# Other start bytes for the buffers that matmuls read, and routing ahead of the first expert's low parts on VectorE

## The chip, the cores and the metric

The kernel runs on one core of a Trainium2 chip, batch 1, 256 tokens, model width 1024, all tensors float32. The metric is the device time of one execution in microseconds (us). Five engines work side by side, each with its own instruction order: PE (TensorE; the profile lists its weight loads as PEld), DVE (VectorE), ACT (ScalarE), POOL (GpSimd) and SP (SyncE, which only issues DMA transfers here). They meet at semaphores.

## The reference: what is computed

Two layers. Layer 0 mixes tokens with a recurrence (RWKV-7) and attention to 256 memory tokens, then runs a dense feed-forward of 2816 hidden columns. Layer 1 uses stick-breaking attention, the same memory attention, and a mixture of 8 experts, of which each token takes two. The parts that matter here:

```python
def swiglu(x, w_gate_up, w_down):
    gate, up = jnp.split(x @ w_gate_up, 2, axis=-1)
    return (jax.nn.silu(gate) * up) @ w_down

def moe_swiglu(x, w_router, w_gate_up, w_down):
    logits = _f32(x @ w_router)
    top_logits, top_idx = lax.top_k(logits, TOP_K)
    top_w = jax.nn.softmax(top_logits, axis=-1)
    combine = jnp.sum(jax.nn.one_hot(top_idx, N_EXPERTS, dtype=jnp.float32) * top_w[..., None], axis=-2).astype(x.dtype)
    y = jnp.zeros_like(x)
    for e in range(N_EXPERTS):
        y = y + combine[..., e:e + 1] * swiglu(x, w_gate_up[e], w_down[e])
    return y

for l in range(2):
    ...
    x = layer_norm(DEEPNORM_ALPHA * x + mix, ln[l, 0], ln[l, 1])
    ff = swiglu(...) if l % 2 == 0 else moe_swiglu(...)
    x = layer_norm(DEEPNORM_ALPHA * x + ff, ln[l, 2], ln[l, 3])
```

## The kernel before

**Precision and products.** Each float32 operand is split into a high part (rounded by ACT to the matmul type fp32r) and a low part (the rest, subtracted by DVE). `product` (line 746) is three matmuls into one PSUM bank: high x high, high x low, low x high. In `mm(out, lhsT, rhs)` the `lhsT` is the stationary operand, loaded into the array by a weight load ahead of each matmul, and the `rhs` is the moving operand that streams through. In names of the profile the moving operand stands first: `bank<-exp_w_hi,gathered_hi` streams 512 columns of an expert's weights through 128 columns of gathered rows.

**Weights.** SP loads pieces into RAW, ACT writes their high part, DVE their low part, PE uses both; `lo_done` tells PE and SP that a low part is there, `piece_used` tells ACT that a place is free again.

**Slabs.** 33 slabs of 256 columns each (`a_slab`, line 769; `operand_hi` and `operand_lo`, called TH and TL, lines 151 and 152) make the projections of x. In 18 of the 29 slabs on x the weights are stationary and the operand moves; in the other 11, and in the 22 gate-and-up tiles of the dense feed-forward, the operand is stationary and the weights move. The first four slabs work on the memory tokens instead (`mem_hi`, `mem_lo`, lines 217 and 218): slabs 0 and 2 move the operand, slabs 1 and 3 hold it stationary. Every one of these is 48 matmuls of 256 columns. The down half of a feed-forward tile is 12 matmuls of 512 columns with `ffn_ht` stationary (line 269).

**Experts.** A pass per expert, a loop of seven and one more. First up to 128 token rows are gathered by matmuls with the dispatch matrix (`gather`, line 1340: uses 4 and 5 for the high halves, 6 and 7 for the low ones; `gather_slots`, line 1355), copied by ACT into `gathered_hi` and by DVE into `gathered_lo` (lines 288 and 289). Then 11 tiles of hidden columns follow: 24 matmuls with `gathered` stationary and 512 weight columns moving, two transposes of the tile before, and 12 matmuls with `exp_ht` stationary (line 305). `scatter` adds the rows of the expert before (8 matmuls with `dispatch_t` stationary and `out` moving). The weights of an expert come in 33 pieces; four places (`MPIECES`) hold high and low parts, so ACT and DVE work at most four pieces ahead (`AHEAD`).

**Before the first expert.** DVE's order is written by hand (line 2343 on): low part of the first piece, routing (top two, softmax, ranks, dispatch matrix), the low half of x (`operand_lo`, 2048 columns), low part of piece 1, the two `gathered_lo` copies, low parts of pieces 2 and 3, and a table of passes for experts with over 128 tokens. PE in the meantime waits for the routing with `kept_warm` (line 753): matmuls of constants into a bank that nobody reads, 384 columns each; the trace records two matmuls for each call.

**Where buffers lie.** `Region` hands out bytes of a partition in 32-byte steps. The built program puts RAW at byte 16,512, which is 129 x 128.

Of the kernel before, what the change touches and what calls it, by code (L numbers as in the profile page):

```python
# [116 lines left out]
def program(nc, x, mem, a_w_in_first, a_mu_first, a_vec, a_w_up, a_a_up, a_g_up, a_r_k, b_w_in,  # L117
            w_kv_shared, mem_kv, w_o, ln, ffn_gate_up, ffn_down, router, exp_gate_up, exp_down, out):
    with ExitStack() as ctx:
# [3 lines left out]
        base = nc.sbuf_base  # L123
        end = nc.sbuf_usable_end
        ctx.enter_context(nc.sbuf_tensor("arena", [P, (end - base) // 4 - 16], F32))
        base = (base + 31) // 32 * 32

        class Region:


            def __init__(self, at, limit):
                self.at, self.limit = at, limit

            def __call__(self, name, shape, dt=F32):
                n = 4
                for s in shape[1:]:
                    n *= s
                t = nc.alloc_sbuf_tensor_at(name, shape, dt, offset=self.at)
                self.at += (n + 31) // 32 * 32
                assert self.at <= self.limit, (name, self.at - self.limit)  # L140
                return t


        main = Region(base, end - 64)
# [3 lines left out]

        X = main("x_tok", [P, NT, D])
        th_at = main.at  # L150
        TH = main("operand_hi", [P, KT, T], F32R)
        TL = main("operand_lo", [P, KT, T], F32R)
        gb_at = main.at
        GB = main("ln_rows", [P, 2, D])
        ID = main("ident", [P, P])
# [26 lines left out]
        BM = main("mid", [P, 2, TILES, NT])  # L182
        WM = main("w_mid", [P, TILES])
        SC = main("state_scale", [P, TILES])
        mk_at = main.at
        MK = main("mem_keys", [P, 2, 2, T])
        MVA = main("mem_values", [P, 2, NT, T])
# [148 lines left out]
        bank = [ctx.enter_context(nc.psum_tensor(f"bank{b}", [P, 512], F32)) for b in range(8)]  # L336
# [224 lines left out]
        def w_o_bank(a):  # L561
            return bank[3 if a == 17 else a % 2]
# [17 lines left out]
        def ring_bank(r):  # L580
            return bank[5 + r % 2]

        def ring_count(p, r):


            n = sum(w == RING[r] for w in RING[:r + 1])
            if RING[r] == "act":
                return ring_act, p * RING_ACT + (RING_ACT0 + n)
            return ring_dve, p * RING_DVE + (RING_DVE0 + n)
# [5 lines left out]
        AHEAD = MPIECES  # L595
# [26 lines left out]

        XH = TH[:, :, :].rearrange("p k t -> p (k t)")
        XL = TL[:, :, :].rearrange("p k t -> p (k t)")

# [116 lines left out]
        def _(pe):  # L742
# [3 lines left out]
            def product(out, lh, ll, rh, rl, start, stop):  # L746


                mm(out, lh, rh, start, False)
                mm(out, lh, rl, False, False)  # L750
                return mm(out, ll, rh, False, stop)
# [17 lines left out]
            def a_slab(a, channels, oh, ol, before=None):  # L769

                s = slabs[A_IDX[a]]
                if a >= 2:

                    if A_KIND[a - 2] != "dve":
                        pe.wait_ge(a_act, A_ACT[a - 2])
                    if A_KIND[a - 2] != "act":
                        pe.wait_ge(a_dve, A_DVE[a - 2])
                for pc in range(2):
                    q = s.first + pc
                    pe.wait_ge(lo_done, q + 1)  # L780
                    wh = WH[:, q % PIECES, :].rearrange("p (k c) -> p k c", k=4)
                    wl = WL[:, q % PIECES, :].rearrange("p (k c) -> p k c", k=4)
                    for kk in range(4):
                        k = 4 * pc + kk
                        if before:
                            before(k)
                        for m in range(2):
                            o = bank[a % 2][:, T * m:T * m + T]
                            cut = slice(P * m, P * m + P)
                            first = k == 0 and m == 0  # L790
                            if channels:
                                last = product(o, wh[:, kk, cut], wl[:, kk, cut], oh[:, k, :], ol[:, k, :],
                                               first, k == KT - 1)
                            else:
                                last = product(o, oh[:, k, cut], ol[:, k, cut], wh[:, kk, :], wl[:, kk, :],
                                               first, k == KT - 1)
                    last.then_inc(piece_used, 1)

            def columns_split(name):

                def before(k):
                    if k % 2 == 0:
                        wait_emptied(pe, name, k // 2)
                return before
# [84 lines left out]
            for a in range(4, 16):  # L889
                if a < 15:  # L890
                    a_slab(a, True, TH, TL, columns_split("tr1") if a == 4 else None)
                if 5 <= a <= 7:
# [213 lines left out]
            def joined(a, ks):  # L1106
# [8 lines left out]
                for k in ks:  # L1115
# [4 lines left out]
                    for m in range(NT):  # L1120
                        cut = slice(P * m, P * m + P)
                        last = product(w_o_bank(a)[:, T * m:T * m + T], TH[:, k, cut], TL[:, k, cut], wh[:, k % 4, :],
                                       wl[:, k % 4, :], k == (6 if a == 15 else 0) and m == 0, False)
# [69 lines left out]
            joined(17, (5,)).then_inc(piece_used, 1)  # L1193
            a_slab(18, False, TH, TL)

# [23 lines left out]
            for f in range(FT + 1):  # L1219
# [5 lines left out]
                for pc in range(2):  # L1225
                    if f < FT:
# [4 lines left out]
                        for kk in range(4):  # L1231
# [3 lines left out]
                            for t in range(NT):  # L1235
                                cut = slice(P * t, P * t + P)
                                last = product(bank[f % 2][:, T * t:T * t + T], TH[:, k, cut], TL[:, k, cut],
                                               wh[:, kk, :], wl[:, kk, :], k == 0 and t == 0, k == KT - 1)
# [28 lines left out]
            for a in range(19, 29):  # L1267
                a_slab(a, a not in (23, 24, 25), TH, TL, columns_split("tr3") if a == 19 else None)
                if a == MEM1:
# [70 lines left out]
            def gather(p, uses):  # L1340

                for r in uses:
                    if p is NONE_BEFORE and r == 6:
                        pe.wait_ge(x2_split, 1)
                    src = XH if r < 6 else XL
                    if r >= 6 or p is not NONE_BEFORE:
                        pe.wait_ge(*ring_count(p, r - 2))
                    b = ring_bank(r)
                    for d in range(4):
                        for t in range(NT):  # L1350
                            at = D * t + P * (4 * (r % 2) + d)
                            last = mm(b[:, P * d:P * d + P], src[:, at:at + P], DI[:, t, :], d == 0 and t == 0, t == NT - 1)
                    last.then_inc(ring2_ready, 1)

            def gather_slots(p):

                pe.wait_ge(*ring_count(p, 6))
                for t in range(NT):
                    last = nc.tensor.transpose(ring_bank(8)[:, P * t:P * t + P], DI[:, t, :].bitcast(F32), ID[:, :])
                last.then_inc(ring2_ready, 1)  # L1360
                pe.wait_ge(*ring_count(p, 7))
                for t in range(NT):
                    last = mm(ring_bank(9)[:, 0:1], DI[:, t, :].bitcast(F32), CPC[:, t:t + 1], t == 0, t == NT - 1)
                last.then_inc(ring2_ready, 1)
# [63 lines left out]
            pe.wait_ge(x2_hi, 1)  # L1428
            pe.wait_ge(disp_ready, 3)
            gather(NONE_BEFORE, (4, 5, 6, 7))  # L1430
            gather_slots(NONE_BEFORE)
            with pe.Fori(0, EXPERTS - 1) as p:
                expert(p)
# [19 lines left out]
        def _(act):  # L1453
# [196 lines left out]
            def outputs(g):  # L1650
                act.wait_ge(sol_mm, SOL_N * g + 5)
                if g < 3:
                    if g == 0:
                        act.wait_ge(state_zero, 1)
                    for n in range(2):
                        i = 2 * g + n
                        for hd, rows in enumerate(HALVES):
                            nc.scalar.activation(S0[rows, i, hd, :], bank[6][rows, 4 * HD + HD * n:5 * HD + HD * n], ACT.Identity,
                                                 scale=SC[rows, i:i + 1])
                copy(y_of(g), bank[6][:, 0:4 * HD]).then_inc(sol_act, 1)  # L1660
# [231 lines left out]
        def _(dve):  # L1892
# [92 lines left out]
            def products(i):  # L1985
# [8 lines left out]
                chain(v.tensor_tensor(chunks(BT[:, i, :]), chunks(BT[:, i, :]), AR[:, i, :, 0, :], ALU.mult))  # L1994
                chain(v.tensor_tensor(SC[:, i:i + 1], EW[:, i % 2, 0, P:P + 1], WM[:, i:i + 1], ALU.mult))
                settle()
# [337 lines left out]
            def lo_parts(p, first, end):  # L2334

                for r in range(first, end):
                    m, pc = pass_pieces[r]
                    dve.wait_ge(hi_done, p * PP + (NF + r + 1))
                    at = MSLOT * MOE_SLOT[m] + MPIECE * pc
                    v.tensor_tensor(MWL[:, RING_AT[r], :], RAW[:, at:at + MPIECE], MWH[:, RING_AT[r], :].bitcast(F32),  # L2340
                                    ALU.subtract).then_inc(lo_done, 1)

            lo_parts(0, 0, 1)
            dve.wait_ge(logits_t_ready, 1)
            v.tensor_copy(LGT[:, :], bank[0][0:EXPERTS, 0:T]).then_inc(logits_t_copied, 1)
            dve.wait_ge(logits_ready, 1)
# [102 lines left out]
                    gathered(p)  # L2449
                    follow(lambda: lo_parts(p + 1, 1, AHEAD))  # L2450

            lo_parts(0, 1, 2)
            gathered(NONE_BEFORE)
            lo_parts(0, 2, AHEAD)

            chain(v.tensor_tensor_scan(POS[:, :], ONE[:, 0:8], OVR[:, :], 0.0, ALU.mult, ALU.add))
            chain(v.memset(NUM[:, :], 0.0))
# [211 lines left out]
```

## Time and profile before

| | |
|---|---|
| median of 3 runs | 1446.64 us (1446.46 to 1446.95) |
| the profiled execution | 1446.53 us |
| span of its trace | 1444.8 us |
| PE busy | 1403.4 us, 97% of the span |
| DVE busy | 1074.4 us, 74% |
| ACT busy | 858.6 us, 59% |
| mean granted TensorE clock | 0.991 |

The busy time of PE counts a matmul from its start to a modelled end, and the next one starts before that end. So the cost of a matmul inside a dense stretch is read from starts: the distance from one start to the next. Dense stretches are counted here from the start of one matmul to that of a later one, divided by the number of steps between. Starts are given in hundredths of a microsecond.

### The profile page before, as it was taken

How to read it: one execution, taken by the hardware profiler on the slowest of the kernel's cores; microseconds unless marked ns; L12 is line 12 of the kernel's file. 1: busy time of each engine (PE TensorE's matmuls, PEld its weight loads, DVE VectorE, ACT ScalarE, POOL GpSimd, SP SyncE). 2: the span in 40 equal slices, each digit the busy share in tenths (PEclk: the TensorE clock that was granted, in tenths of full speed). 3: DMA queues.
4: the chain of work that ended last, by engine and by line, in shares of the span. 5: the costliest groups of instructions: out<-in, count | busy, mean ns of one | idle time of the engine just before them, and what ended most of it. 6: DMA issues, size and time to landing. Idle time of an engine off the chain costs nothing.

```text
span 1444.8 us, 22324 instructions
## 1 busy us (share of the span) xinstructions
PE 1403.4 (97%) x8327; PEld 1183.4 (82%) x8327; DVE 1074.4 (74%) x1233; ACT 858.6 (59%) x993; POOL 89.7 (6%) x126
## 2 busy tenths in 40 slices
PE   7999999999999999999999999999999999999995
PEld 7887788899998986878888888888888888888884
DVE  4477766655555643488888888898898888888887
ACT  4554444344443447257777777777767777777772
POOL 1353021000000003000000000000000000000000
PEclk9999999999999999999999999999999999999998
DMA  9430025765543420659899999999999999999991
GB/s 307 149 122 29 2 64 159 218 215 179 175 132 117 163 71 0 226 183 358 286 367 367 310 366 367 311 366 337 338 366 310 367 366 310 366 366 310 366 363 61
DMA packets 293712, 355.20 MB, mean 246 GB/s; under 512 B 7116, under 2 KB 266250, under 8 KB 293642
## 3 DMA queue, kind: packets, MB, share of 16 engines
q1 hardware_dynamic: 293642, 354.25, 73.4%
q8 instruction: 46, 0.75, 0.2%
q14 instruction: 24, 0.20, 0.0%
HBM read 353.17 MB, written 1.05 MB: 245 GB/s over the span
## 4 chain that ended last, share of the span: by engine, by line
PE 92%; DVE 5%; ACT 1%; issue 1%; DMA 0%; POOL 0%; SPq 0%; DVEq 0%
PE bank L744 90%; PE bank L1401 1%; PE bank L765 0%; DVE x_tok L2253 0%; DVE operand_lo L1917 0%; DVE bn L2235 0%; DVE inverse L2110 0%; DMA ln_rows<-in_mem 0%; DVE products L2107 0%; PE bank L1247 0%; DVE w_lo L1912 0%; PE bank L873 0%; DVE exp_w_lo L2340 0%; DVE x_tok L2258 0%; ACT operand_hi L1455 0%
## 5 line engine op out<-in xcount | busy, mean ns | idle before, releaser
L2340 DVE TENSOR_TENSOR exp_w_lo<-raw,exp_w_hi 128x2048 fp32r<-128x2048 f32 x264 | 599.8, 2289 | 74.2 <-ACT exp_w_hi L1455 73.0
L1455 ACT ACTIVATE exp_w_hi<-raw 128x2048 fp32r<-128x2048 f32 x264 | 498.7, 1911 | 18.9 <-PE bank L744 18.9
L744 PE MATMUL bank<-exp_w_hi,gathered_hi 128*128 128x512 f32 x704 | 286.8, 407 | 0.0
L744 PE MATMUL bank<-exp_w_lo,gathered_hi 128*128 128x512 f32 x704 | 279.0, 396 | 0.0
L744 PE MATMUL bank<-exp_w_hi,gathered_lo 128*128 128x512 f32 x704 | 278.5, 396 | 0.0
L1912 DVE TENSOR_TENSOR w_lo<-raw,w_hi 128x1024 fp32r<-128x1024 f32 x132 | 157.5, 1228 | 55.9 <-ACT w_hi L1455 55.5
L744 PEld LDWEIGHTS bank<-exp_w_hi,gathered_lo 128*128 128x128 f32 x704 | 132.6, 188 | 32.4
L744 PEld LDWEIGHTS bank<-exp_w_lo,gathered_hi 128*128 128x128 f32 x704 | 133.2, 189 | 28.2
L744 PEld LDWEIGHTS bank<-exp_w_hi,gathered_hi 128*128 128x128 f32 x704 | 132.8, 189 | 28.1
L744 PE MATMUL bank<-w_hi,operand_hi 128*128 128x256 f32 x528 | 152.0, 288 | 2.9 <-DVE x_tok L2228 1.6
L744 PE MATMUL bank<-w_lo,operand_hi 128*128 128x256 f32 x528 | 149.1, 282 | 0.0
L744 PE MATMUL bank<-w_hi,operand_lo 128*128 128x256 f32 x528 | 149.1, 282 | 0.0
L1455 ACT ACTIVATE w_hi<-raw 128x1024 fp32r<-128x1024 f32 x132 | 133.5, 1054 | 24.1 <-PE bank L744 22.8
L744 PE MATMUL bank<-exp_w_hi,exp_ht_hi 128*128 128x512 f32 x352 | 137.6, 391 | 0.9 <-DVE exp_ht_lo L1917 0.9
L744 PE MATMUL bank<-exp_w_hi,exp_ht_lo 128*128 128x512 f32 x352 | 137.5, 391 | 0.0
L744 PE MATMUL bank<-exp_w_lo,exp_ht_hi 128*128 128x512 f32 x352 | 137.0, 389 | 0.0
L1455 ACT ACTIVATE exp_ht_hi<-bank 128x256 fp32r<-128x256 f32 x88 | 33.8, 385 | 121.4 <-PE bank L1401 121.4
L744 PEld LDWEIGHTS bank<-w_hi,operand_hi 128*128 128x128 f32 x528 | 100.7, 191 | 6.4 <-DVE x_tok L2228 1.8
L744 PEld LDWEIGHTS bank<-w_lo,operand_hi 128*128 128x128 f32 x528 | 100.9, 191 | 0.9
L744 PEld LDWEIGHTS bank<-w_hi,operand_lo 128*128 128x128 f32 x528 | 100.8, 191 | 0.0
L744 PE MATMUL bank<-operand_hi,w_hi 128*128 128x256 f32 x288 | 83.8, 291 | 0.2 <-DVE operand_lo L1917 0.2
L744 PE MATMUL bank<-operand_hi,w_lo 128*128 128x256 f32 x288 | 82.2, 285 | 0.0
(344 smaller groups left out, 1952.8 us busy)
## 6 DMA issues: line engine op xcount, KB each, us to landing
raw<-in_exp_gate_up SPq DMA_DIRECT2D x176, 1024.0 KB, 9.4
raw<-in_exp_down SPq DMA_DIRECT2D x88, 1024.0 KB, 11.5
raw<-in_ffn_gate_up SPq DMA_DIRECT2D x44, 512.0 KB, 5.3
raw<-in_a_w_in_first SPq DMA_DIRECT2D x11, 1024.0 KB, 5.4
raw<-in_ffn_down SPq DMA_DIRECT2D x22, 512.0 KB, 6.2
raw<-in_w_o SPq DMA_DIRECT2D x8, 1024.0 KB, 5.1
raw<-in_w_kv_shared SPq DMA_DIRECT2D x6, 1024.0 KB, 4.9
raw<-in_mem_kv SPq DMA_DIRECT2D x4, 1024.0 KB, 10.3
```

The source lines that it names most:

```text
L744: return nc.tensor.matmul(out, lhsT, rhs, start=start, stop=stop, skip_group_check=True)
L1401: last = nc.tensor.transpose(bank[4 + 3 * ((j - 1) % 2)][:, P * q:P * q + P], EH[:, P * q:P * q + P], ID[:, :])
L1455: return nc.scalar.activation(out, in_, ACT.Copy)
L1912: v.tensor_tensor(WL[:, q % PIECES, :], RAW[:, at:at + PIECE], WH[:, q % PIECES, :].bitcast(F32), ALU.subtract).then_inc(lo_done, 1)
L2340: v.tensor_tensor(MWL[:, RING_AT[r], :], RAW[:, at:at + MPIECE], MWH[:, RING_AT[r], :].bitcast(F32), ALU.subtract).then_inc(lo_done, 1)
```

## The change

The diff has four parts. The arena's base is rounded up to 128 bytes instead of 32. `at_line` lets a region move on to a given byte within a line of 128. It is called ahead of `operand_hi` with 64, ahead of `ln_rows` with 0, and ahead of `mem_keys` with 0. On DVE the low part of piece 0 no longer stands ahead of the routing; it takes the place that piece 1 had, ahead of the `gathered_lo` copies, and piece 1 moves behind them. On PE one more `kept_warm` of three matmuls stands between the first `gather` and the first `gather_slots`.

```diff
-        base = (base + 31) // 32 * 32
+        base = (base + 127) // 128 * 128
...
+            def at_line(self, bytes_in=0):
+                self.at += (bytes_in - self.at) % 128
...
         th_at = main.at
+        main.at_line(64)
         TH = main("operand_hi", [P, KT, T], F32R)
         TL = main("operand_lo", [P, KT, T], F32R)
+        main.at_line()
         gb_at = main.at
...
         SC = main("state_scale", [P, TILES])
+        main.at_line()
         mk_at = main.at
         MK = main("mem_keys", [P, 2, 2, T])
...
             gather(NONE_BEFORE, (4, 5, 6, 7))
+            kept_warm(bank[4], 3)
             gather_slots(NONE_BEFORE)
...
-            lo_parts(0, 0, 1)
             dve.wait_ge(logits_t_ready, 1)
...
-            lo_parts(0, 1, 2)
+            lo_parts(0, 0, 1)
             gathered(NONE_BEFORE)
-            lo_parts(0, 2, AHEAD)
+            lo_parts(0, 1, AHEAD)
```

Start of the buffers within a line of 128 bytes, as the two built programs have them:

| buffer | before | after |
|---|---|---|
| `raw`, `w_hi`, `w_lo`, `exp_w_hi`, `exp_w_lo`, `exp_ht_hi`, `exp_ht_lo`, `x_tok` | 0 | 0 |
| `mem_hi`, `mem_lo` | 64 | 64 |
| `operand_hi`, `operand_lo` | 0 | 64 |
| `ln_rows`, `ident` and the other constants | 0 | 0 |
| `mem_keys`, `mem_values`, `ffn_ht_hi`, `ffn_ht_lo` | 96 | 0 |
| `gathered_hi`, `gathered_lo`, `dispatch`, `dispatch_t`, `out_hi`, `out_lo` | 96 | 0 |

All slices that matmuls take of these are whole multiples of 512 bytes behind the start. RAW stays at byte 16,512, so the first line of the diff moves nothing.

DVE ahead of the first expert, before (`logits_t` opens the routing; `operand_lo` here is the low half of x that is gathered):

```order
L2340 TENSOR_TENSOR exp_w_lo<-raw,exp_w_hi 128x2048
L2345 COPY logits_t<-bank 8x256
...
L1917 TENSOR_TENSOR operand_lo<-x_tok,operand_hi 128x2048
L2340 TENSOR_TENSOR exp_w_lo<-raw,exp_w_hi 128x2048
L2406 CAST gathered_lo<-bank 128x512 x2
L2340 TENSOR_TENSOR exp_w_lo<-raw,exp_w_hi 128x2048 x2
L2456 SCALAR_TENSOR_TENSOR over_position<-ones,over 128x8
```

DVE at the same place now:

```order
L2351 COPY logits_t<-bank 8x256
L2353 COPY logits<-bank 128x16
...
L1924 TENSOR_TENSOR operand_lo<-x_tok,operand_hi 128x2048
L2347 TENSOR_TENSOR exp_w_lo<-raw,exp_w_hi 128x2048
L2412 CAST gathered_lo<-bank 128x512 x2
L2347 TENSOR_TENSOR exp_w_lo<-raw,exp_w_hi 128x2048 x3
L2462 SCALAR_TENSOR_TENSOR over_position<-ones,over 128x8
```

One low part stood ahead of the routing and none does now; one stands ahead of the two copies in both, and three instead of two behind them.

PE between the first gather and the first expert, before:

```order
L744 MATMUL bank<-mask_upto_after_upto,ones 128x384 x2
L744 MATMUL bank<-dispatch,operand_hi 128x128 x16
L744 MATMUL bank<-dispatch,operand_lo 128x128 x16
L1359 MATMUL bank<-ident,dispatch 128x128 x2
L744 MATMUL bank<-combine_of_slot_tok,dispatch 128x1 x2
```

PE at the same place now:

```order
L750 MATMUL bank<-mask_upto_after_upto,ones 128x384 x2
L750 MATMUL bank<-dispatch,operand_hi 128x128 x16
L750 MATMUL bank<-dispatch,operand_lo 128x128 x16
L750 MATMUL bank<-mask_upto_after_upto,ones 128x384 x3
L1365 MATMUL bank<-ident,dispatch 128x128 x2
L750 MATMUL bank<-combine_of_slot_tok,dispatch 128x1 x2
```

Three matmuls of constants stand behind the gather; nothing else on PE moves, and the orders of ACT, POOL and SP are the same.

## Rows read from the trace of the kernel before

**Rows 1.** The page, part 4: the chain that ended last, shares by engine
```profile
PE 92%; DVE 5%; ACT 1%; issue 1%; DMA 0%; POOL 0%; SPq 0%; DVEq 0%
```

**Rows 2.** Timeline of PE, one expert pass: start us, us, engine, line, operation, out<-moving,stationary
```profile
931.49 0.40 PE L744 MATMUL bank<-exp_w_lo,gathered_hi 128*128 128x512 f32 x1
...
939.43 0.39 PE L744 MATMUL bank<-exp_w_hi,gathered_lo 128*128 128x512 f32 x1
...
987.24 0.39 PE L744 MATMUL bank<-exp_w_hi,exp_ht_hi 128*128 128x512 f32 x1
...
989.73 0.40 PE L744 MATMUL bank<-exp_w_hi,exp_ht_lo 128*128 128x512 f32 x1
989.97 0.39 PE L744 MATMUL bank<-exp_w_hi,gathered_hi 128*128 128x512 f32 x1
```

**Rows 3.** Timeline of PE in the dense feed-forward: gate and up, then down
```profile
407.39 0.28 PE L744 MATMUL bank<-w_lo,operand_hi 128*128 128x256 f32 x1
...
410.13 0.39 PE L744 MATMUL bank<-w_hi,ffn_ht_hi 128*128 128x512 f32 x1
...
412.70 0.40 PE L744 MATMUL bank<-w_hi,ffn_ht_lo 128*128 128x512 f32 x1
```

**Rows 4.** Timeline of PE: three slabs on the memory operand, then slabs on x
```profile
22.13 0.28 PE L744 MATMUL bank<-w_hi,mem_hi 128*128 128x256 f32 x1
...
27.79 0.28 PE L744 MATMUL bank<-mem_hi,w_hi 128*128 128x256 f32 x1
...
33.44 0.28 PE L744 MATMUL bank<-w_hi,mem_hi 128*128 128x256 f32 x1
...
38.78 0.28 PE L744 MATMUL bank<-w_hi,mem_lo 128*128 128x256 f32 x1
...
44.01 0.28 PE L744 MATMUL bank<-operand_hi,w_hi 128*128 128x256 f32 x1
...
49.89 0.28 PE L744 MATMUL bank<-operand_lo,w_hi 128*128 128x256 f32 x1
```

**Rows 5.** Groups of PE by form: names, shapes, xcount | busy us, mean ns of one
```profile
L744 PE MATMUL bank<-exp_w_hi,gathered_hi 128*128 128x512 f32 x704 | 286.8, 407 | 0.0
...
L744 PE MATMUL bank<-w_hi,operand_hi 128*128 128x256 f32 x528 | 152.0, 288 | 2.9 <-DVE x_tok L2228 1.6 <-DVE operand_lo L1917 0.9 <-DVE y_norm_chan L2143 0.3
...
L744 PE MATMUL bank<-exp_w_hi,exp_ht_hi 128*128 128x512 f32 x352 | 137.6, 391 | 0.9 <-DVE exp_ht_lo L1917 0.9
```

**Rows 6.** Stretches: us, busy PE PEld DVE ACT POOL (xcount), PEclk, DMA share, GB/s
```profile
624.00:627.20 3.20, 2.34 (x18) 2.06 (x18) 3.20 (x4) 3.20 (x3) 0.00 (x0) 1.00 0.00 0
627.20:634.00 6.80, 6.64 (x18) 5.32 (x18) 6.72 (x30) 2.69 (x4) 0.00 (x0) 0.50 1.01 325
980.00:1000.00 20.00, 20.00 (x90) 16.22 (x90) 17.56 (x13) 14.82 (x12) 0.00 (x0) 1.00 1.08 364
```

**Rows 7.** Timeline of PE from the routing to the first expert, idle in brackets
```profile
614.71 1.45 PE L744 MATMUL bank<-mask_upto_after_upto,ones 128*128 128x384 f32 x4
616.87 0.29 PE L1327 MATMUL bank<-ident,logits_t 8*128 8x8 f32 x2 [0.71 <-DVE logits_t L2345]
...
626.87 0.44 PE L1359 MATMUL bank<-ident,dispatch 128*128 128x128 f32 x2 [0.80 <-DVE gathered_lo L2406]
...
628.34 0.77 PE L744 MATMUL bank<-exp_w_hi,gathered_hi 128*128 128x512 f32 x1
...
639.42 0.38 PE L1401 MATMUL bank<-ident,exp_h 128*128 128x128 f32 x2
```

**Rows 8.** Timeline of DVE: the first low part; then two in a later pass
```profile
614.27 2.23 DVE L2340 TENSOR_TENSOR exp_w_lo<-raw,exp_w_hi 128x2048 fp32r<-128x2048 f32 x1
...
946.78 4.48 DVE L2340 TENSOR_TENSOR exp_w_lo<-raw,exp_w_hi 128x2048 fp32r<-128x2048 f32 x2
```

**Rows 9.** Timeline of PE where the first of those two low parts is used
```profile
949.26 0.48 PE L744 MATMUL bank<-exp_w_hi,gathered_hi 128*128 128x512 f32 x1
```

**Rows 10.** Who waited for whom, 640 to 1430 us: us in total, times, longest us
```profile
ACT exp_w_hi L1455 <- PE bank L744: 18.9, 24, 1.5
```

## The prediction

> **What bounds the kernel now.** I read the chain of waits first: PE alone carries 92% of it [rows 1], so a nanosecond off a PE matmul counts, unless a stretch is fed by another engine. Next come starts in dense stretches, since the page's durations overlap. In an expert pass the gate and up matmuls run from 931.49 to 939.43 in 34 steps, 233.5 ns each; the down matmuls of the same 512 columns take 226.4 ns a step (987.24 to 989.73, 11 steps), or 227.5 counted to the next group (989.97, 12 steps) [rows 2]. The grouped durations agree: 407 ns against 391 [rows 5]. What differs is the stationary operand: `gathered` starts 96 bytes behind a line, `exp_ht` on one; the moving weights lie on a line in both. That it is not gate-and-up against down is shown by the dense feed-forward: its down matmuls hold `ffn_ht` stationary, 96 bytes behind a line, and take 233.6 ns (410.13 to 412.70, 11 steps) [rows 3].
>
> At 256 columns the trace has starts of 0 and 64. The slabs on x move an operand that starts on a line: 120.0 ns (44.01 to 49.89, 49 steps). The memory operand starts at 64: slab 2 moves it at 117.7 ns (27.79 to 33.44, 48 steps); slabs 1 and 3 hold it stationary at 117.9 (22.13 to 27.79, 48 steps) and 113.6 (33.44 to 38.78, 47 steps) [rows 4]. With the operand stationary on a line the feed-forward has 119.1 ns (407.39 to 410.13, 23 steps) [rows 3]. So starting 64 bytes apart from the weights is a little better than starting alike, and 96 is worst.
>
> Last, the clock: from 627.2 to 634.0 us its granted share is 0.50, the lower level of 1.2 GHz, after a stretch in which PE was busy 2.34 of 3.20 us with small matmuls and waits [rows 6]. The first expert starts inside it: its 36 gate and up matmuls take 11.08 us (628.34 to 639.42) [rows 7], against 36 x 233.5 ns = 8.4 us in a later pass.
>
> **The change, part by part.** All sums are made against the profiled execution's 1446.53 us (span 1444.8 us, 1.7 us around it, which stays); the median is 0.1 us higher.
>
> *Base.* RAW's byte was a multiple of 128 already: nothing.
>
> *`gathered`, 96 to 0.* 704 matmuls in each of three forms [rows 5], 2112. They should take what `exp_ht` takes; I take 227.0, between the two ways of counting [rows 2]. 2112 x 6.5 ns = 13.7 us. Bounds: nothing, if the start was not the cause, and 2112 x 13 = 27.5 us, if they fell as far below 226.4 as slab 3 lies below 120.0; `exp_ht` is the nearest row, same width, same start.
>
> *`ffn_ht`, 96 to 0.* 22 tiles x 12 = 264 matmuls, 233.6 to 227.0: 1.7 us. *Scatter, both operands from 96 to 0*: 72 matmuls of 512 columns at the same 6.5 ns, 0.5 us, bounded by nothing and twice that.
>
> *`operand`, 0 to 64, stationary.* 528 x 3 = 1584 matmuls [rows 5], 119.1 ns now. The memory slabs gave 117.9 once and 113.6 once with just this layout; I take their mean, 115.8: 1584 x 3.3 = 5.2 us. Bounds: 1584 x 1.2 ns = 1.9 us and 1584 x 5.5 ns = 8.7 us. *Moving*: 18 slabs x 48 = 864 matmuls, 120.0 to 117.7: 2.0 us; bounds nothing and 864 x 6.4 ns = 5.5 us.
>
> Against all these terms speaks a rule of the Trainium skill ("TensorE: Matmul & The Clock Gate", Part 2, step by step): PE reads the streaming operand and the weights through two independent SBUF ports, so loading the next weights takes nothing from the running matmul; and "SBUF — State Buffer", Specifications (TRN2), puts the cacheline at 16 bytes, of which 0, 64 and 96 are all multiples. By both, no start would be better than another. The trace disagrees, 233.5 against 226.4 ns for one shape; it is kept as a rival below.
>
> *Are these stretches PE's alone?* Mid-pass DVE is busy 17.56 of 20 us and ACT 14.82 [rows 6], and ACT waits for a place that PE must free, not for data [rows 10]. So the loads are ahead of ACT. DMA shows a share of 1.08 at 364 GB/s there [rows 6], no rest: a faster PE (24 x 6.5 ns a tile, 2% of it) has to come out of that lead. I take it to last through a pass; that it doesn't is the third rival. DVE is closest at the start of a pass: two low parts take 4.48 us from 946.78, so the first ends near 949.02 [rows 8], and PE uses it at 949.26 [rows 9]: 0.24 us of room. DVE's work there hangs on the end of tile 0; PE's 36 gate and up matmuls in between shorten by 0.23 us, so the room is gone. I charge 0.1 us for each of eight passes, 0.8 us; bounds nothing and 0.25 x 8 = 2 us.
>
> *Routing first.* Without the low part (2.23 us from 614.27 [rows 8]) DVE can copy the logits as soon as PE has them. PE's two warm calls, four records of 0.32 us from 614.71, end at 616.0, and its transposes now start at 616.87 after 0.71 us of idling [rows 7]: the routing comes 0.87 us earlier, no more, because the warm matmuls stand in front. DVE keeps one low part ahead of the copies, so they come 0.87 us earlier too.
>
> *Warm matmuls behind the gather.* Three calls, six records of 0.32 us, 1.93 us. The gather ended 0.80 us ahead of 626.87 [rows 7], at 626.07; now at 625.2, so the warm matmuls end near 627.1 and the first expert starts some 0.2 us later than before. The 0.87 us is spent there. In return PE has no idle gap, and I expect the higher level to hold: 11.08 - 8.4 = 2.7 us. Three low parts instead of two now stand ahead of the table of passes on DVE, and the product of gate and up for tile 0 queues behind that table; one low part more is 2.24 us, half of 4.48 [rows 8], less the 0.87 us of the earlier routing is 1.4 us later, while PE comes 2.5 us earlier to the transposes that want this product. I charge 0.3 us for it; bounds nothing and 1.4. Net 2.7 - 0.2 - 0.3 = 2.2 us gained; bounds a loss of 1.6 us (the clock falls all the same and DVE comes late) and a gain of 2.7.
>
> Sum: 13.7 + 1.7 + 0.5 + 5.2 + 2.0 + 2.2 - 0.8 = 24.5 us. 1446.5 - 24.5 = **1422.0 us**.
>
> **The rivals.**
>
> *Operands settle in the fast pattern of slab 3 everywhere.* Stationary 8.7, moving 5.5 us instead of 7.2 together: 7.0 us more, 1415.0. For it: 47 steps in a row at 113.6. Against it: slab 1, with the same layout, never came below 117.9 on average.
>
> *Operands gain nothing from 64*, since the memory slabs owe their pace to something else, other places of `w_hi` say: 1429.2. For it: two slabs of one layout differ by 4.3 ns, so the start is not all.
>
> *The experts are fed too slowly.* DMA and DVE have little rest [rows 6, 8], and half of the 13.7 us turns into waits for low parts: 1428.9.
>
> *The clock falls anyway* in the stretch of small matmuls: 1424.7.
>
> *The start byte costs nothing*, and `exp_ht` and `gathered` differ for another reason, their place in the tile's order say: the line terms fall away, DVE's charge too; only 2.2 us is left, 1444.3. Against it: `ffn_ht` has the place of `exp_ht` and the pace of `gathered` [rows 2, 3]. The rule above would have it so.
>
> *A 64-byte start costs like a 96-byte one, in each of 2448 operand matmuls*: it decides once it costs more than the other terms bring, (13.7 + 1.7 + 0.5 + 2.2 - 0.8) / 2448 = 7.1 ns a matmul. At twice the price seen at 96, 13 ns, it costs 31.8 us against 17.3: 1461. Against it: `mem_hi`, the same start, is faster in three slabs of three [rows 4].
>
> **How the numbers follow.** Forecast 1422.0: 0.50. Fast pattern 0.13, operands nothing 0.12, fed too slowly 0.10, clock falls 0.07, start byte without effect 0.05, slower 0.03. The likeliest has its bounds within some 5 us. The range takes in the fast pattern down to 1412, where the scatter and a little of `gathered` come better too, and upward the cases without gain on the operands or with half of the experts' gain, and a lower clock beside them (1429.2 + 2.7): 1412 to 1432, with about 0.85 inside. A measurement of this kernel can tell about 0.2%, 2.9 us, from no change: faster 0.92, same 0.05, slower 0.03.
>
> **What would show it.** Gate and up steps at 227 ns, with durations that fall from 407 to about 391; `ffn_ht` steps at 227; operand steps between 113 and 118; a granted clock of 1.00 from 600 us to the last pass; transposes of the logits right behind the warm matmuls. Waits of PE for `exp_w_lo`, or of ACT for `raw`, would show the experts fed too slowly. The prediction is wrong if the gate and up steps stay at 233 ns: then the start byte was not what set `exp_ht` apart.

## The result and the profile after

| | before | after |
|---|---|---|
| median | 1446.80 us (4 runs) | 1433.84 us (4 runs, 1431.96 to 1436.63) |
| the profiled execution | 1446.53 us | 1431.96 us |
| span of its trace | 1444.8 us | 1430.2 us |

The ratio is 0.991, 95% interval 0.9889 to 0.9931: 13.0 us faster between the medians. The forecast was 1422.0 us, 24.5 us faster, with a range of 1412 to 1432; the result lies above the range. The four runs spread over 4.7 us, and their mean granted clocks from 0.993 (1432.12 us) to 0.990 (1435.56 and 1436.63 us).

The first place to look is an expert pass, where the largest term of the sum lay. The timeline of PE in the changed kernel, first rows of two passes that are four apart, and rows in between (start us, us, engine, line, operation, out<-moving,stationary):

```profile
816.87 0.48 PE L750 MATMUL bank<-exp_w_hi,gathered_hi 128*128 128x512 f32 x1
...
914.00 0.39 PE L750 MATMUL bank<-exp_w_hi,exp_ht_lo 128*128 128x512 f32 x1
...
916.04 0.39 PE L750 MATMUL bank<-exp_w_hi,exp_ht_lo 128*128 128x512 f32 x1
...
917.17 0.39 PE L750 MATMUL bank<-exp_w_lo,gathered_hi 128*128 128x512 f32 x1
...
925.07 0.40 PE L750 MATMUL bank<-exp_w_hi,gathered_lo 128*128 128x512 f32 x1
...
1216.81 0.48 PE L750 MATMUL bank<-exp_w_hi,gathered_hi 128*128 128x512 f32 x1
```

Gate and up: 917.17 to 925.07 in 34 steps is 232.4 ns, where the same 34 steps of [rows 2] had 233.5 and the forecast 227.0. Down: 914.00 to 916.04 in 9 steps is 226.7 ns, as before. A whole pass takes (1216.81 - 816.87) / 4 = 99.99 us. The pass starts of the kernel before, in the same view, and the same tile of the dense feed-forward ten tiles apart:

```profile
287.59 0.39 PE L744 MATMUL bank<-w_hi,ffn_ht_hi 128*128 128x512 f32 x1
...
375.12 0.39 PE L744 MATMUL bank<-w_hi,ffn_ht_hi 128*128 128x512 f32 x1
...
831.08 0.48 PE L744 MATMUL bank<-exp_w_hi,gathered_hi 128*128 128x512 f32 x1
...
1231.46 0.48 PE L744 MATMUL bank<-exp_w_hi,gathered_hi 128*128 128x512 f32 x1
```

There a pass took 400.38 / 4 = 100.10 us. So the change bought 0.11 us a pass, 0.9 us in eight for all that a pass holds, where 13.7 us were expected of `gathered` alone. Pass times repeat within 0.04 us over a trace, from the second pass on, which makes them the measure of the experiments below.

The dense feed-forward did better. The same view of the changed kernel: the start of a tile's down half and that of another ten tiles on, and between them the first and the last start of one down half.

```profile
285.07 0.39 PE L750 MATMUL bank<-w_hi,ffn_ht_hi 128*128 128x512 f32 x1
...
369.94 0.39 PE L750 MATMUL bank<-w_hi,ffn_ht_hi 128*128 128x512 f32 x1
...
395.40 0.39 PE L750 MATMUL bank<-w_hi,ffn_ht_hi 128*128 128x512 f32 x1
...
397.96 0.40 PE L750 MATMUL bank<-w_hi,ffn_ht_lo 128*128 128x512 f32 x1
```

A tile (48 matmuls with the operand stationary, 12 with `ffn_ht`) takes 8.49 us, (369.94 - 285.07) / 10, against 8.75 before, (375.12 - 287.59) / 10. The down half hardly moved: 395.40 to 397.96 in 11 steps is 232.7 ns against 233.6 [rows 3]. So the operand brought it. The slabs, same view: the memory slabs 1 to 3, and two slabs on x with the operand moving, 46 steps each.

```profile
21.25 0.29 PE L750 MATMUL bank<-w_hi,mem_hi 128*128 128x256 f32 x1
...
26.70 0.28 PE L750 MATMUL bank<-mem_hi,w_hi 128*128 128x256 f32 x1
...
32.15 0.28 PE L750 MATMUL bank<-w_hi,mem_hi 128*128 128x256 f32 x1
...
37.68 0.28 PE L750 MATMUL bank<-w_hi,mem_lo 128*128 128x256 f32 x1
...
77.89 0.28 PE L750 MATMUL bank<-operand_lo,w_hi 128*128 128x256 f32 x1
...
83.11 0.28 PE L750 MATMUL bank<-operand_hi,w_lo 128*128 128x256 f32 x1
...
84.50 0.28 PE L750 MATMUL bank<-operand_lo,w_hi 128*128 128x256 f32 x1
...
89.91 0.28 PE L750 MATMUL bank<-operand_hi,w_lo 128*128 128x256 f32 x1
```

The memory slabs have the places of before, yet slabs 1 to 3 now take 113.5, 113.5 and 117.7 ns a step, where [rows 4] had 117.9, 117.7 and 113.6. The slabs on x show the same two values: 113.5 ns (77.89 to 83.11) and 117.6 ns (84.50 to 89.91). One layout, two paces: a slab takes one of them and keeps it. In the table the means are taken over distances from one start to the next inside dense stretches of a product in the two traces (some 1,700 of the 2,112 steps for `gathered`; over the 1,851 and 1,864 that the two traces hold it is 233.1 before and 232.5 after, so the change is worth 0.9 to 1.3 us there).

| products (moving, stationary) | matmuls | before | after | forecast | worth by these means |
|---|---|---|---|---|---|
| exp_w, gathered | 2112 | 233.2 | 232.7 | 227.0 | 0.9 us |
| exp_w, exp_ht | 1056 | 227.1 | 227.8 | 227.0 | -0.7 us |
| w, ffn_ht | 264 | 233.1 | 232.4 | 227.0 | 0.2 us |
| w, operand | 1584 | 119.6 | 114.2 | 115.8 | 8.5 us |
| operand, w | 864 | 119.9 | 116.5 | 117.7 | 2.9 us |

Last, the routing. The timeline of PE after, and two rows of the same stretch on DVE (brackets: idle before, and what ended it):

```profile
602.57 1.45 PE L750 MATMUL bank<-mask_upto_after_upto,ones 128*128 128x384 f32 x4
603.95 0.29 PE L1333 MATMUL bank<-ident,logits_t 8*128 8x8 f32 x2
...
612.99 2.15 PE L750 MATMUL bank<-mask_upto_after_upto,ones 128*128 128x384 f32 x6
614.98 0.38 PE L1365 MATMUL bank<-ident,dispatch 128*128 128x128 f32 x2
...
615.56 0.48 PE L750 MATMUL bank<-exp_w_hi,gathered_hi 128*128 128x512 f32 x1
...
625.12 0.44 PE L1407 MATMUL bank<-ident,exp_h 128*128 128x128 f32 x2 [0.94 <-DVE exp_h L2451]
```

```profile
614.41 6.68 DVE L2347 TENSOR_TENSOR exp_w_lo<-raw,exp_w_hi 128x2048 fp32r<-128x2048 f32 x3
...
624.64 0.42 DVE L2451 TENSOR_TENSOR exp_h<-exp_silu,bank 128x256 f32<-128x256 f32 x1 [0.29 <-DVE rank_of_pass L2480]
```

The transposes of the logits stand right behind the warm matmuls, and the first expert's 36 matmuls take 615.56 to 625.12, 9.56 us instead of the 11.08 of [rows 7]. 0.94 us of it is PE waiting for `exp_h`, which DVE reaches only behind three low parts and the table of passes. The clock that was at 0.50 here [rows 6] now stays up. The stretches of both kernels (us, busy PE PEld DVE ACT POOL, PEclk, DMA share, GB/s), after:

```profile
100.40:107.40 7.00, 7.00 (x31) 6.22 (x30) 5.77 (x16) 5.43 (x16) 0.00 (x0) 0.51 0.45 152
537.40:541.00 3.60, 3.60 (x13) 2.59 (x11) 1.18 (x2) 3.57 (x8) 0.96 (x2) 0.53 0.00 0
606.00:612.99 6.99, 6.63 (x46) 5.27 (x45) 6.73 (x22) 4.12 (x4) 0.00 (x0) 1.00 0.00 0
615.56:625.30 9.74, 8.80 (x40) 6.86 (x40) 9.30 (x41) 5.08 (x7) 0.00 (x0) 1.00 0.80 258
```

and before:

```profile
105.00:108.60 3.60, 3.60 (x20) 3.60 (x19) 2.76 (x9) 3.60 (x14) 0.00 (x0) 0.53 0.43 152
545.20:552.20 7.00, 7.00 (x21) 5.05 (x21) 3.57 (x4) 5.71 (x11) 3.01 (x4) 0.51 0.00 0
```

The lower level also comes near 100 and near 540 us in both, longer now in the one kernel and now in the other, and near 15 us in this trace of the changed kernel alone. Nothing seen here ties these places to the change, so a microsecond or two between single executions is not read as its work.

### The profile page after: what moved, and what is told of

Same layout as the page of the kernel before. It is cut to its first block, busy times and chain, and to the rows that moved or that the text cites. A ratio compares the mean times of both kernels' runs of the same rounds, so it can differ in the third digit from the quotient of the medians.

```text
span 1430.2 us, 22336 instructions
## 1 busy us (share of the span) xinstructions
PE 1388.9 (97%) x8333; PEld 1171.9 (82%) x8333; DVE 1074.6 (75%) x1233; ACT 858.5 (60%) x993; POOL 90.0 (6%) x126
## 4 chain that ended last, share of the span: by engine, by line
PE 55%; DVE 1%; issue 0%; ACT 0%; DVEq 0%
PE bank L750 54%; PE bank L1407 1%; DVE bn L2242 0%; DVE x_tok L2260 0%; DVE x_tok L2494 0%; DVE x_tok L2265 0%; PE bank L1365 0%; DVE out_lo L2417 0%; ACT out_hi L1838 0%; DVE exp_ht_lo L1924 0%; DVE exp_h L2451 0%; ACT exp_ht_hi L1462 0%; DVE mean_var L2249 0%; DVE variance_eps L2251 0%; DVEq L2486 0%
## 5 line engine op out<-in xcount | busy, mean ns | idle before, releaser
L750 PE MATMUL bank<-w_hi,operand_lo 128*128 128x256 f32 x528 | 146.2, 277 | 0.0
```

Of the source, the lines that this page charges most:

```text
L750: return nc.tensor.matmul(out, lhsT, rhs, start=start, stop=stop, skip_group_check=True)
```

## The experiments

The table gives each run's median and its ratio to the kernel before in the same session. "Apart" is the distance from the moving weights' start to the buffer's start, modulo 256 bytes: `gathered` was 224 apart before and is 128 apart after, `exp_ht` 0 in both, the slab operand 0 before and 64 after. (In the built programs `exp_w_hi` starts at byte 98,432 and `exp_ht_hi` at 92,288; `gathered_hi` moved from 213,344 to 213,504.)

| run | what it is | median us | ratio, 95% interval |
|---|---|---|---|
| operand_alone | before, operand 64 apart | 1436.38 | 0.9933, 0.9919 to 0.9946 |
| order_alone | before, DVE and PE order of after | 1444.54 | 0.9991, 0.9982 to 1.0000 |
| gathered_plus_128 | after, gathered 0 apart | 1427.87 | 0.9874, 0.9858 to 0.9889 |
| gathered_plus_160 | after, gathered 32 apart | 1441.25 | 0.9958, 0.9941 to 0.9975 |
| gathered_plus_192 | after, gathered 64 apart | 1438.42 | 0.9947, 0.9933 to 0.9960 |
| gathered_plus_384 | after, gathered 0 apart, a line of 256 further | 1425.85 | 0.9839, 0.9817 to 0.9861 |
| exp_ht_plus_128 | gathered_plus_128, exp_ht 128 apart | 1435.10 | 0.9915, 0.9898 to 0.9931 |
| weights_moved | after, the weights moved to gathered | 1426.28 | 0.9865, 0.9849 to 0.9882 |
| operand_32_apart | gathered_plus_128, operand 32 apart | 1429.84 | 0.9876, 0.9860 to 0.9893 |
| operand_96_apart | gathered_plus_128, operand 96 apart | 1429.19 | 0.9889, 0.9872 to 0.9905 |
| operand_128_apart | gathered_plus_128, operand 128 apart | 1434.96 | 0.9919, 0.9903 to 0.9936 |
| operand_192_apart | gathered_plus_128, operand 192 apart | 1428.44 | 0.9881, 0.9864 to 0.9897 |

### Parts of the change alone

```diff
         th_at = main.at
+        main.at += 64
         TH = main("operand_hi", [P, KT, T], F32R)
         TL = main("operand_lo", [P, KT, T], F32R)
+        main.at += 448
         gb_at = main.at
```

> The kernel before with one edit: operand_hi and operand_lo start 64 bytes further on, everything behind them 512 bytes further on, so that only the slab operand changes its place against a line. By the trace of the changed kernel the stationary operand steps fall from 119.6 to 114.2 ns (1584 matmuls, 8.6 us) and the moving ones from 119.9 to 116.5 (864, 2.9 us): 11.5 us less, 1435.1 us, nearly the whole gain of the change. If the slabs owe their pace to the other edits as well (the constants or the memory keys that moved with them), less than half of it: above 1440 us.

Measured: 1436.38 us, 9.5 us below the 1445.87 of its session, and the feed-forward tile in its PE timeline:

```profile
286.04 0.40 PE L746 MATMUL bank<-w_hi,ffn_ht_hi 128*128 128x512 f32 x1
...
371.90 0.40 PE L746 MATMUL bank<-w_hi,ffn_ht_hi 128*128 128x512 f32 x1
```

8.59 us a tile against 8.75. The operand carries most of the 13.0 us. Its steps are 115.2 ns stationary and 116.2 moving; that the stationary ones were 114.2 in the changed kernel is the share of slabs that fell into the faster of the two paces.

```diff
             gather(NONE_BEFORE, (4, 5, 6, 7))
+            kept_warm(bank[4], 3)
             gather_slots(NONE_BEFORE)
...
-            lo_parts(0, 0, 1)
             dve.wait_ge(logits_t_ready, 1)
...
-            lo_parts(0, 1, 2)
+            lo_parts(0, 0, 1)
             gathered(NONE_BEFORE)
-            lo_parts(0, 2, AHEAD)
+            lo_parts(0, 1, AHEAD)
```

> The kernel before with only the routing ahead of the first low part on VectorE and the three warm matmuls; no buffer moves. The forecast gave this part 2.2 us: 1444.4 us, with a granted clock of 1.00 at the first expert. Rival: the clock holds, but exp_h of tile 0 comes late or the first expert waits elsewhere, and nothing is left of it: 1446 to 1447 us.

Measured: 1444.54 us, 1.3 us less than its session's before, with an interval that just touches 1. Its timeline of PE, and its stretch of the first 36 matmuls:

```profile
616.53 1.45 PE L744 MATMUL bank<-mask_upto_after_upto,ones 128*128 128x384 f32 x4
...
629.52 0.48 PE L744 MATMUL bank<-exp_w_hi,gathered_hi 128*128 128x512 f32 x1
...
639.09 0.44 PE L1401 MATMUL bank<-ident,exp_h 128*128 128x128 f32 x2 [0.92 <-DVE exp_h L2445]
```

```profile
629.52:639.09 9.57, 8.65 (x39) 6.66 (x38) 9.13 (x41) 5.08 (x7) 0.00 (x0) 1.00 0.77 255
```

From the warm matmuls to the transposes of `exp_h` it takes 639.09 - 616.53 = 22.56 us, in the kernel before 639.42 - 614.71 = 24.71 [rows 7]: 2.15 us less, at a granted clock of 1.00. The wait of 0.92 us for `exp_h` is the same as in the changed kernel. The size is settled in the trace for this stretch; the medians alone would leave it near the edge of what can be told. The profiled execution as a whole took 1446.59 us, no less than before: ahead of this stretch it had lost 616.53 - 614.71 = 1.82 us, with the clock at 0.50 near 14 and 140 us and for longer near 550, where the kernel before had less of it. That the order holds the clock up does not rest on one trace: from 600 to 640 us the granted clock is 0.91 in the kernel before and 0.96 in operand_alone, which have the old order, and 1.00 in each of the twelve traces with the new one.

### What sets the pace of `gathered`

```diff
         main.at_line()
+        main.at += 128
         mk_at = main.at
```

(192, 384 and 160 in the place of 128 in the other three.)

> The changed kernel with mem_keys and all that lies from there on (gathered, ffn_ht, dispatch, out) 128 bytes further on: still on a line of 128, but now at 128 of 512 like the weights and like exp_ht; in the changed kernel they are at 0 of 512. Theory A, the distance to the moving operand's start counts over more than 128 bytes: gated and up steps fall from 232.7 to exp_ht's 227.0 (2112 matmuls, 12.0 us) and ffn_ht's from 231.6 to 227 (264, 1.2 us): 1420.6 us. Theory B, only the start within 128 bytes counts and another thing holds gathered back: no change, 1433.8 us, steps at 232 to 233 ns. Theory C, what counts is that gathered and ffn_ht lie far up, above byte 200,000, and exp_ht at 92,288: no change, 1433.8 us.

> The changed kernel with mem_keys and all that lies from there on 192 bytes further on: 64 bytes behind the weights' place in a line, as the slab operand has it against its weights. Theory A, the distance counts: gathered steps lose as much as the operand's did from 0 to 64 apart, 2 to 6.5 ns below 227: 220.5 to 225 ns, 2112 matmuls and 264 of ffn_ht, 18 to 28 us below the changed kernel: 1406 to 1416 us. Theory C, the place far up holds them back whatever the start: 1433.8 us, steps at 232 to 233 ns.

> The changed kernel with mem_keys and all behind it 384 bytes further on: gathered and ffn_ht 256 bytes apart from the weights. If places repeat every 256 bytes, gathered steps are those of gathered_plus_128 (227 to 228.5 ns), 1427.9 us; if they repeat every 512, something else, as far as 233 ns and 1434 to 1438 us.

> The changed kernel with mem_keys and all behind it 160 bytes further on: gathered and ffn_ht 32 bytes apart from the weights, between gathered_plus_128 (0 apart, 228.5 ns, 1427.9 us) and gathered_plus_192 (64 apart, 233.5 ns, 1438.4 us). If the pace goes smoothly with the distance: some 231 ns, 1433 us. If 0 apart is a point by itself: 233 ns or more, 1438 us.

Measured, first the starts of two passes four apart in gathered_plus_128:

```profile
819.88 0.48 PE L751 MATMUL bank<-exp_w_hi,gathered_hi 128*128 128x512 f32 x1
...
1215.23 0.48 PE L751 MATMUL bank<-exp_w_hi,gathered_hi 128*128 128x512 f32 x1
```

then in gathered_plus_192:

```profile
821.07 0.48 PE L751 MATMUL bank<-exp_w_hi,gathered_hi 128*128 128x512 f32 x1
...
1222.67 0.48 PE L751 MATMUL bank<-exp_w_hi,gathered_hi 128*128 128x512 f32 x1
```

in gathered_plus_384:

```profile
820.02 0.48 PE L751 MATMUL bank<-exp_w_hi,gathered_hi 128*128 128x512 f32 x1
...
1215.27 0.48 PE L751 MATMUL bank<-exp_w_hi,gathered_hi 128*128 128x512 f32 x1
```

and in gathered_plus_160:

```profile
824.76 0.47 PE L751 MATMUL bank<-exp_w_hi,gathered_hi 128*128 128x512 f32 x1
...
1225.66 0.47 PE L751 MATMUL bank<-exp_w_hi,gathered_hi 128*128 128x512 f32 x1
```

A pass takes 98.84 us at 0 apart (395.35 / 4), 100.40 at 64 apart, 98.81 at 0 apart one line of 256 further and 100.23 at 32 apart (400.90 / 4), against 99.99 in the changed kernel. The steps of `gathered` are 228.5, 233.5 and 228.3 ns; at 32 apart (gathered_plus_160) they are 233.1. Theories B and C fall: a move of 128 bytes, from one multiple of 128 to another, is worth 1.15 us a pass, and the buffer lies as far up as ever. Theory A holds in that the distance counts over more than 128 bytes, and 256 bytes further on the pace is that of 0 again. Its second half fails: 64 apart, the good place for the 256-column products, is a bad one for 512 columns. There is no slope from 0 to 64 either, since 32 is as bad as 64. At 64 apart `exp_ht`, which had not moved, rose to 229.3 ns too. In its 64 groups straight behind `gathered`, steps 2 to 6 take 231.5 ns and steps 7 to 11 226.8; in the kernel before, 226.7 and 226.6. So what the group before leaves behind is carried into the next one and, at 0 apart, dies out within its twelve matmuls.

```diff
         EH = mh("exp_h", [P, MW])
+        mh.at += 128
         EHH = mh("exp_ht_hi", [P, 2, MW], F32R)
```

> The kernel of gathered_plus_128 (1427.9 us) with exp_ht_hi and exp_ht_lo 128 bytes further on: still on a line of 128, but now 128 bytes apart from the weights over 512, as gathered stood in the changed kernel. Theory A (the distance to the weights counts over more than 128 bytes): the down steps rise from 227 to the 232 to 233 ns that gathered had there, 1056 matmuls x 5 to 6 ns = 5.3 to 6.3 us more, 1433 to 1434 us. Theory B (the start within 128 bytes): 227 ns still, 1427.9 us.

Measured: the down steps rise from 226.9 to 233.0 ns, and the pass starts show

```profile
820.59 0.48 PE L752 MATMUL bank<-exp_w_hi,gathered_hi 128*128 128x512 f32 x1
...
1220.05 0.48 PE L752 MATMUL bank<-exp_w_hi,gathered_hi 128*128 128x512 f32 x1
```

a pass of 99.87 us, 1.03 more than gathered_plus_128; 132 steps x 6.1 ns are 0.8 of it, the rest is `gathered`, up from 228.5 to 229.6. The time, 1435.1 us, is 1 us above what theory A had. So `exp_ht` was fast because it had the weights' place, and loses it when it is moved by a multiple of 128.

These runs all move the stationary operand, and could still mean that each buffer has good and bad places of its own. The next one moves the weights instead:

```diff
-        base = (base + 127) // 128 * 128
+        base = (base + 127) // 128 * 128 + 128
...
+        main.at += 384
         mk_at = main.at
```

> The changed kernel with everything from the first buffer on 128 bytes further on (raw, all weights, exp_ht, mem, operand), and mem_keys and all behind it 512 bytes further on in all, so that gathered, ffn_ht and out keep their place in a line of 512. So the weights are moved to gathered in place of gathered to the weights: 0 apart over 256 bytes, with gathered on the very place where it took 232.7 ns. If the distance between the two operands sets the pace: gathered steps near 228.5 ns, exp_ht near 227, 1426 to 1428 us. If each buffer's own place does (128 over 256 good, 0 bad): gathered still 232 to 233, exp_ht now 233, 1438 to 1441 us.

Measured: 1426.28 us, and

```profile
817.78 0.48 PE L751 MATMUL bank<-exp_w_hi,gathered_hi 128*128 128x512 f32 x1
...
1213.18 0.48 PE L751 MATMUL bank<-exp_w_hi,gathered_hi 128*128 128x512 f32 x1
```

a pass of 98.85 us, `gathered` at 228.5 and `exp_ht` at 226.9 ns. `gathered` has the place, modulo 512, at which it took 232.7 in the changed kernel. So it is the distance to the weights, and no place of `gathered` by itself. RAW, the low parts and `exp_ht` moved along with `exp_w_hi` here, so that the moving operand is what counts, and not a neighbour that other engines use at the same time, is likely but not shown apart.

### The slab operand's distance

```diff
-        main.at_line(64)
+        main.at_line(32)
```

(at_line(96) in the second, 128 bytes in its place in the third, at_line(64) and 128 bytes more in the fourth; against gathered_plus_128, mem_keys and all behind it keep their places. In the fourth `ln_rows`, `ident` and the other constants move on by 128 bytes too.)

> The kernel of gathered_plus_128 (1427.9 us) with the slab operand 32 instead of 64 bytes behind the weights' place. Stationary operand steps were 119.6 ns at 0 apart and 114 to 115.5 at 64, moving ones 119.9 and 116.3. If the pace goes smoothly with the distance: near 117.5 and 118, 1584 x 2.5 + 864 x 1.8 ns = 5.5 us more, 1433.4 us. If any distance but 0 will do for 256 columns: 1427.9 us or below.

> The kernel of gathered_plus_128 (1427.9 us) with the slab operand 96 instead of 64 bytes behind the weights' place. At 32 apart the stationary steps were 118.4 ns, at 64 some 115 to 116, at 0 119.6. If 64 is the best point between two bad ones: 118 ns, 1429 to 1432 us. If it goes on falling: 113 to 114 ns, 1424 to 1426 us, the fastest so far.

> The kernel of gathered_plus_128 (1427.9 us) with the slab operand 128 instead of 64 bytes behind the weights' place. If the 256-column products go by a line of 128 bytes, this is like 0 apart: 119.6 and 119.9 ns, 1584 x 4 + 864 x 3.6 ns = 9.5 us more, 1437 us. If they go by 256 bytes as the 512-column ones do, it is a new distance and the pace another one: within 5 us of 1427.9.

> The kernel of gathered_plus_128 (1427.9 us) with the slab operand 192 instead of 64 bytes behind the weights' place. By a line of 128 bytes it is the same as 64: 114 to 116 ns, 1427.9 us. By 256 bytes it is 64 on the other side; if the pace only goes by how far apart: the same again; if the side counts: other than 1427.9 by up to 9 us.

Measured, the starts of a tile's down half ten tiles apart at 32, then 128, then 192 apart:

```profile
284.87 0.40 PE L751 MATMUL bank<-w_hi,ffn_ht_hi 128*128 128x512 f32 x1
...
371.60 0.40 PE L751 MATMUL bank<-w_hi,ffn_ht_hi 128*128 128x512 f32 x1
```

```profile
287.10 0.39 PE L751 MATMUL bank<-w_hi,ffn_ht_hi 128*128 128x512 f32 x1
...
374.50 0.39 PE L751 MATMUL bank<-w_hi,ffn_ht_hi 128*128 128x512 f32 x1
```

```profile
283.56 0.40 PE L751 MATMUL bank<-w_hi,ffn_ht_hi 128*128 128x512 f32 x1
...
370.16 0.40 PE L751 MATMUL bank<-w_hi,ffn_ht_hi 128*128 128x512 f32 x1
```

8.67, 8.74 and 8.66 us a tile, against 8.55 in gathered_plus_128 at 64 apart. At 128 the steps are 119.6 ns stationary and 119.1 moving, nearly those of 0 apart, and 1434.96 us is not far from the 1437 that this was to give: for 256 columns 0 and 128 are equally bad on the mean. But their steps are not alike: at 0 nine in ten moving steps take 120 ns, at 128 they scatter from 115 to 123, so the line of 128 is not the rule here either. No distance tried beats 64; the time goes up by 1.3 us at 96 and 2.0 at 32, which their intervals don't keep apart from gathered_plus_128.

| apart | 0 | 32 | 64 | 96 | 128 | 192 | 224 |
|---|---|---|---|---|---|---|---|
| 512 columns, gathered stationary | 228.0 to 228.5 | 233.1 | 233.5 | | 232.7 | | 233.2 |
| 512 columns, exp_ht stationary | 226.9 to 227.1 | | | | 233.0 | | |
| 256 columns, operand stationary | 119.6 | 118.4 | 114.2 to 116.1 | 117.5 | 119.6 | 117.8 | |
| 256 columns, operand moving | 119.9 | 116.9 | 115.2 to 116.5 | 119.9 | 119.1 | 115.7 | |

(Mean ns from start to start in dense stretches. For `exp_ht` only runs with `gathered` 0 apart, and for `gathered` at 0 only those with `exp_ht` 0 apart, so that neither disturbs the other.)

The layout with `gathered`, `ffn_ht` and `exp_ht` 0 apart and the operand 64 apart has the lowest medians of the study: 1425.85, 1426.28 and 1427.87 us in its three forms, against 1433.84 of the change and 1446.80 before.

## Why the prediction missed

**The step that failed** is "*`gathered`, 96 to 0* ... They should take what `exp_ht` takes". It rested on reading `exp_ht` as a buffer that starts on a line and `gathered` as one "96 bytes behind a line". The places were reduced modulo 128 from the first, because the change speaks of lines of 128. By the bytes, `exp_ht` lay 0 apart from its weights modulo 256, and the change puts `gathered` 128 apart: on a line, and still not at `exp_ht`'s distance. The term brought 0.9 instead of 13.7 us. That `gathered` does come to `exp_ht`'s pace at the right distance is shown by gathered_plus_128, _384 and weights_moved. On the mean it stops at 228.0 to 228.5, 1 to 1.5 ns short, and the trace shows where. The two transposes stand between a tile's two dozens of `gathered` matmuls. In gathered_plus_128 the 72 dozens straight behind `exp_ht` take 226.7 ns over steps 2 to 11, just as `exp_ht` does; the 80 behind the transposes take 231.2 in steps 2 to 6 and 229.4 in steps 7 to 11. So the missing nanosecond is lost behind the transposes and not to the distance.

**`ffn_ht`** failed with it: 232.4 instead of 227.0 ns, 0.2 instead of 1.7 us. **Scatter** brought 0.1 instead of 0.5 us: `out` and `dispatch_t` were moved together and lie 0 apart from each other before and after, and 68 of their 72 steps go from 231.5 to 230.5 ns. The forecast's own sign of being wrong, gate and up steps that stay at 233, is what the trace shows. Its conclusion there went too far, though: the start byte does set `exp_ht` apart, but relative to the weights that move past it.

**The operand** was under-sized: 8.5 us stationary and 2.9 moving by the means, against 5.2 and 2.0. The mechanism held, and the bounds held the size (8.7 and 5.5 us). The two memory slabs that were averaged to 115.8 are two paces of one layout, and in this trace the stationary slabs mostly took the faster one. The rival of the fast pattern everywhere came true, nearly, for the stationary operand alone.

**Routing first**: 2.2 us forecast, 2.15 in the trace of order_alone between the same two events. That the sum is met is partly luck, as the parts were mis-sized in both directions. The wait for `exp_h` costs 0.94 us, not 0.3 (its bound was 1.4). The first expert starts sooner after the warm matmuls than before, not 0.2 us later: 615.56 - 602.57 = 12.99 us against 13.63 [rows 7]. The transposes behind the gather do start 0.25 us later (614.98 - 602.57 = 12.41 us against 12.16), as forecast; what was overlooked is that they ran for the most part at the lower clock: from them to the first expert it was 1.47 us before [rows 7] and is 0.58 now.

**DVE late at the start of a pass**, 0.8 us, did not come. Between before and gathered_plus_128 a pass fell by 1.26 us, and 264 steps x 4.7 ns are 1.24. Nothing of that gain turned into a wait, so "the experts are fed too slowly" is out as well, at steps 4 ns faster than in the changed kernel.

**The start byte costs nothing** is out: the same instructions in the same order take 228.5 or 233.5 ns as one group of buffers moves by 64 bytes. The Trainium skill ("TensorE: Matmul & The Clock Gate", Part 2, step by step) has the two operands read through independent ports; the trace disagrees in that their distance costs up to 6 ns in 512 columns and 5 in 256. Where in the machine this arises was not tried.

Two more rivals fall by the rows above: the operands gained from 64 bytes, so neither "nothing" nor "like a 96-byte one" holds for them, and the clock did not fall. A 64-byte distance does cost as much as the old one in 512 columns (233.5 ns), where the forecast did not use it.

By parts the change comes to 0.9 + 0.2 + 0.1 - 0.7 + 8.5 + 2.9 + 2.15 = 14.05 us, against 14.6 between the two profiled executions and 13.0 between the medians.

## What to carry to other kernels

When two buffers differ in pace, write down both operands' full byte addresses and vary one of them before naming the unit: a remainder modulo the line one has in mind can make unlike places look alike. In this kernel, of the distances tried, 512-column fp32r matmuls want both operands to start at the same byte modulo 256, and 256-column ones 64 bytes apart; the best distance of one shape is a bad one for the other. A per-pass or per-tile time from starts in the trace settles a tenth of a per cent that medians of runs do not. And a mean over a group hides where its time goes: taken step by step, and by what ran ahead of the group, it told a bad distance (slow to the end of the group) from a disturbance that dies out (the first steps slow).

## What was not expected of the hardware

- The pace of matmuls with a weight load each depends on the distance of the two operands' starts, and is the same again 256 bytes further on: 98.84, 98.81 and 98.85 us a pass in three layouts at 0 apart modulo 256, 99.99 at 128.
- At 64 apart, 256-column slabs settle, some of them after a few steps, at either 113.5 or 117.7 ns a step and hold it, and the same slab may take either: the memory slabs changed sides with no byte moved.
- A group's pace reaches into the next one: with `gathered` 64 apart, the unmoved `exp_ht` took 229.3 instead of 226.9 ns, and with `exp_ht` 128 apart the unmoved `gathered` 229.6 instead of 228.5. `ffn_ht` at 0 apart took 227.5 ns behind an operand 96 apart and 232.0 behind one 192 apart. The scatter's own operands are 0 apart in every run, yet its steps take 230.5 ns in the changed kernel and 227.9 in gathered_plus_128; its neighbours' pace would explain it, but its place against the weights changed as well.
